# Prompt attention taken by query tile, with the compressed branch of four heads as one job and the value products a slot later

## The chip, the cores and the metric

One program on one core of a Trainium2 chip. The metric is device time in microseconds; the times below are the median of three runs and one profiled execution.

## The reference, cut to what matters

One step of a hybrid decoder layer for a prompt of 1024 tokens and a sample group. The change is in the sparse attention of the prompt (`_nsa_prompt`): 8 query heads in 2 key groups of 4, head width 64. Each head attends three ways, and the three results are added under sigmoid gates: o_c over the compressed keys (32 blocks of 32 tokens), o_s over the selected blocks (16 of 64 tokens, which here is the whole prompt), o_w over the last 512 tokens.

```python
def _masked_softmax(s, mask):
    ...
    p = jnp.exp(s - m)
    return p / jnp.maximum(jnp.sum(p, axis=-1, keepdims=True), 1e-30)
...
    o = g[:, :, 0] * o_c + g[:, :, 1] * o_s + g[:, :, 2] * o_w
```

Everything else (projections, LRU, GLA, merge, MLP) is the same before and after.

## The kernel before

Matmuls run in fp16 with each fp32 operand split into a high and a low part, so one product is three matmuls (high x high, high x low, low x high).

`prompt_attention` is a software pipeline over a list of jobs. A job is one (head, 128-token query tile i, branch): C (compressed, 4(i+1) keys), S (selected, i+1 key tiles) or W (window, up to 5 key tiles). Heads of a group are the outermost loop (hh), then query tiles i = 0..7, then the two groups g, then C, S, W: 4 x 8 x 2 x 3 = 192 jobs. Each engine walks through slots j = 0..195 in order, and in each slot does a fixed list of steps for several jobs of different age:

- PE (L1423 on): `score(j)` (two matmuls per 512 keys into one of two pairs of PSUM banks; it waits for the exponential of job j-2); six matmuls of the "fill" (L298, below); `values(j-4)` (three matmuls of 64 columns per key tile into bank 6, L1416; it waits for the low parts of the transposed probabilities and for the combination of job j-5); `turn(j-2)` (one fp32 transpose per key tile into bank 4 or 5, L1400; groups of up to four tiles take the banks in turn).
- ACT: evacuation of a finished fill chunk (L310), the first term of the combination for a C job (L1464), `turned_out(j-2)` (high part of the transposed probabilities out of PSUM, L1449), the exponential of job j (L1491), and in some slots the high split of a fill weight tile (L278).
- DVE: after every third job the factors gate / sum (L1543, L1544); `maximum(j)` (bias and row minimum, L1514 and others); `combine(j-4)` for S and W (L1554); `turned_low(j-2)` (low part, L1457); in some slots the low split of a fill weight tile (L282).
- POOL: one `guard` per three jobs (L1355), and the split of the next head's queries into high and low parts (L1346, L1349) before that head starts.

The products of C have only 4(i+1) rows, since the transposed probabilities of one head have as many partitions as there are block keys.

The fill is work of a later stage that is put between the steps: 16 weight tiles of a projection, each 3 chunks of 24 matmuls of 352 columns (1152 in all, spread evenly over the slots). One chunk accumulates in PSUM bank 7 alone, so the next chunk's first matmul waits for ACT to evacuate the last. Weights come by SP's queue (L272) two tiles ahead, and results leave by SP (L315). The stage ends when all results are stored; then the next block transposes the attention output (L1588).

## Time and profile before

| what | us |
| --- | --- |
| median of 3 runs (2073.21 to 2076.18) | 2075.61 |
| the profiled execution | 2077.82 |
| its span (first to last instruction) | 2076.0 |
| PE busy in the span | 1959.9 |
| DVE busy | 1177.6 |
| ACT busy | 820.8 |
| POOL busy | 162.0 |

The span is one execution; the time beside it is that execution's own, 1.8 us more. A matmul's shown duration contains its way through the array, so matmuls overlap in the rows: what one costs PE in a stream is the distance from its start to the next one's start. A row of the timeline that merges several instructions gives the first start and the whole length.

### The profile page before, as it was taken

Reading aid. Unit: us, or ns where it says so; the run is one execution under the profiler, and the core shown is the slowest. Engines: PE = TensorE matmul, PEld = TensorE weight load, DVE = VectorE, ACT = ScalarE, POOL = GpSimd, SP = SyncE. Lnnn points to the kernel's source line nnn. Section 1 sums busy time; section 2 is a strip of 40 time slices with the busy share of each in tenths; the row PEclk is TensorE's granted clock in tenths of the full one; section 3 lists DMA queues with packets and bytes.
Section 4 is the critical chain, followed back from the end, with each engine's and each line's share of the span. In section 5 each row is a group of like instructions: output and inputs, shape, how many; then the busy total and the mean of one; then the engine's idle time right before and its main releaser. Section 6 shows DMA issues by size and latency. Waiting matters only on the chain. (4 is left out here: it accounts for less than half of the span.)

```text
span 2076.0 us, 39573 instructions
## 1 busy us (share of the span) xinstructions
PE 1959.9 (94%) x15573; PEld 1395.0 (67%) x15573; DVE 1177.6 (57%) x2400; ACT 820.8 (40%) x1539; POOL 162.0 (8%) x232
## 2 busy tenths in 40 slices
PE   6999978799999998999999999999999999999998
PEld 5786645466666666566666666666786786687687
DVE  5330152577878785473234555576774774674684
ACT  4322233466666662472332333333323322322332
POOL 2300032201010000010011211000000000000000
PEclk9999989899999999999999999999999999999998
DMA  7712454211111103103102194201121121122112
GB/s 221 200 40 69 144 165 137 70 43 43 43 43 43 43 23 89 41 32 104 41 10 78 55 294 134 62 21 51 32 72 51 41 61 53 31 62 70 33 41 85
DMA packets 199908, 154.22 MB, mean 74 GB/s; under 512 B 10321, under 2 KB 185590, under 8 KB 199674
## 3 DMA queue, kind: packets, MB, share of 16 engines
q1 hardware_dynamic: 190522, 139.00, 22.8%
q0 software_dynamic: 4416, 10.57, 1.8%
q8 instruction: 118, 1.93, 0.4%
q10 hardware_dynamic: 4800, 2.30, 0.4%
q14 instruction: 52, 0.43, 0.1%
HBM read 124.66 MB, written 31.33 MB: 75 GB/s over the span
## 5 line engine op out<-in xcount | busy, mean ns | idle before, releaser
L226 PE MATMUL ps<-hH,wH 128*128 128x352 f16 x816 | 168.0, 315 | 3.4 <-DVE wL L176 1.9
L226 PE MATMUL ps<-hL,wH 128*128 128x352 f16 x816 | 167.7, 315 | 0.0
L226 PE MATMUL ps<-hH,wL 128*128 128x352 f16 x816 | 167.6, 315 | 0.0
L2774 PE MATMUL ps<-arena,wH 128*128 128x264 f16 x1024 | 157.2, 276 | 1.5 <-DVE wL L2912 1.5
L298 PE MATMUL ps<-hH,wH 128*128 128x352 f16 x480 | 152.0, 317 | 3.3 <-ACT cmpT L310 2.7
L298 PE MATMUL ps<-hH,wL 128*128 128x352 f16 x480 | 151.9, 317 | 0.0
L298 PE MATMUL ps<-hL,wH 128*128 128x352 f16 x480 | 151.8, 316 | 0.0
L1457 DVE SCALAR_TENSOR_TENSOR oL<-ps,oL 128x512 f16<-128x512 f32 (+7 forms) x256 | 112.1, 459 | 63.9 <-ACT oL L1449 62.4
L2753 PE MATMUL ps<-hH,wH 128*128 128x352 f16 x720 | 146.6, 313 | 1.7 <-DVE wL L2906 1.7
L2753 PE MATMUL ps<-hH,wL 128*128 128x352 f16 x720 | 146.6, 313 | 0.0
L2753 PE MATMUL ps<-hL,wH 128*128 128x352 f16 x720 | 146.6, 313 | 0.0
L205 DVE SCALAR_TENSOR_TENSOR wL<-w,wH 128x1024 f16<-128x1024 f32 x28 | 34.5, 1233 | 182.9 <-ACT wH L198 182.9
L2933 DVE TENSOR_TENSOR arena<-arena 128x1056 f32<-128x1056 f32 x32 | 40.3, 1259 | 152.9 <-ACT arena L2840 152.9
L1491 ACT ACTIVATE oL<-ps,pastat 128x640 f32<-128x640 f32 (+9 forms) x192 | 106.8, 556 | 27.0 <-DVE pastat L1514 26.7
L1449 ACT ACTIVATE oL<-ps 128x512 f16<-128x512 f32 (+7 forms) x256 | 98.5, 411 | 47.5 <-PE ps L1400 45.6
L226 PEld LDWEIGHTS ps<-hH,wH 128*128 128x128 f16 x816 | 79.7, 98 | 48.1 <-issue 3.9
L2774 PEld LDWEIGHTS ps<-arena,wH 128*128 128x128 f16 x1024 | 99.8, 98 | 17.6 <-DVE wL L2912 2.6
L226 PEld LDWEIGHTS ps<-hH,wL 128*128 128x128 f16 x816 | 80.4, 99 | 42.9
L226 PEld LDWEIGHTS ps<-hL,wH 128*128 128x128 f16 x816 | 80.3, 98 | 42.9
L1400 PE MATMUL ps<-cst,oL 128*128 128x128 f32 (+7 forms) x592 | 102.4, 283 | 5.8 <-DVE oL L1457 5.7
L2365 PE MATMUL ps<-oH,arena 128*128 128x352 f16 x576 | 102.5, 313 | 0.4 <-DVE arena L2385 0.4
L2840 ACT ACTIVATE arena<-ps 128x1056 f32<-128x1056 f32 x32 | 33.6, 1050 | 167.9 <-PE ps L2753 166.4
(466 smaller groups left out, 4131.6 us busy)
## 6 DMA issues: line engine op xcount, KB each, us to landing
w<-in_mlp_w SPq DMA_DIRECT2D x64, 512.0 KB, 4.2
w<-in_w_in SPq DMA_DIRECT2D x36, 512.0 KB, 4.6
hH<-gates SPq DMA_DIRECT2D x24, 528.0 KB, 4.4
gates<-cmpT SPq DMA_DIRECT2D x20, 528.0 KB, 3.0
paw<-in_w_in SPq DMA_DIRECT2D x16, 512.0 KB, 4.7
hL<-in_w_branch SPq DMA_DIRECT2D x24, 256.0 KB, 4.3
arena<-xTd SPq DMA_DIRECT2D x8, 528.0 KB, 7.6
fxn<-in_x_prompt SPq DMA_DIRECT2D x8, 512.0 KB, 6.0
```

Of the source, the lines that this page charges most:

```text
L205: self.k.nc.vector.scalar_tensor_tensor(self.k.wL[:, slot % 2, :, :], self.k.w32[:, slot, :, :], WS, self.k.wH[:, slot % 2, :, :], ALU.mul ...
L226: ins = nc.tensor.matmul(k.ps[:, 3 * parity + c, 0:CH], w[:, kt, :], x[:, kt, c * CH:(c + 1) * CH], start=(kt == 0 and x is inH and w is w ...
L298: ins = k.nc.tensor.matmul(k.ps[:, self.bank, 0:CH], w[:, i % 2, kt, :], x[:, kt, c * CH:(c + 1) * CH], start=(m == 0), stop=(m == 3 * KD ...
L1400: ins = nc.tensor.transpose(k.ps[0:n, 4 + bank, u * P:(u + 1) * P], prob[:, j % 3, (a + u) * P:(a + u) * P + n], k.c('ident'))
L1449: nc.scalar.activation(probH[0:n, j % 3, a:a + len(tiles), :].rearrange("p u n -> p (u n)"), k.ps[0:n, 4 + bank, 0:w], ACT.Copy, scale=PS) ...
L1457: nc.vector.scalar_tensor_tensor(at[0], k.ps[0:n, 4 + bank, 0:len(tiles) * P], PS, at[1], ALU.mult, ALU.subtract).then_inc(low_out[bank], 1)
L1491: nc.scalar.activation(prob[:, j % 3, 0:width(j)], scores(j), ACT.Exp, scale=-1.0, bias=stat[:, NEG, j % 12:j % 12 + 1], accum_out=stat[:, ...
L2365: ins = nc.tensor.matmul(k.ps[:, 3 * s + c, 0:CH], w[:, s, kt, :], x[:, 4 * z + kt, c * CH:(c + 1) * CH], start=(kt == 0 and w is wH and x ...
L2753: ins = nc.tensor.matmul(k.ps[:, 3 * p + c, 0:CH], w[:, p, kt, :], x[:, kt, c * CH:(c + 1) * CH], start=(kt == 0 and w is k.wH and x is k. ...
L2774: ins = nc.tensor.matmul(k.ps[:, 2 * (r % 4) + c, 0:N], w[:, r % 4, kt, :], x[:, c * N:(c + 1) * N], start=(kt == 0 and w is wH and part = ...
L2840: nc.scalar.activation(cols3(sq[:, i % 3, :]), dense_out(k.ps, i % 2), ACT.Relu, scale=1 / WS).then_inc(relu_made, 1)
L2933: tt(sq[:, i % 3, :], sq[:, i % 3, :], sq[:, i % 3, :], ALU.mult).then_inc(sq_made, 1)
```

## The change

- The jobs go by query tile: tile i outermost, then group g; for each (i, g) first one C job for the four heads of the group together, then S and W of each of the four heads. That is 9 jobs per (i, g) and 144 in all, in 149 slots.
- The joint C job scores each head against the 32 block keys (8 small matmuls) side by side in one bank; its maximum, subtraction, exponential and sum are taken for four heads at once (L1627 on); its probabilities are put in 128 columns (32 per head, cleared first), so that one full 128 x 128 transpose turns them, and its products use a value matrix with the four heads' copies on the diagonal (`vcH`, `vcL`): three matmuls of 128 rows and 256 columns.
- S and W of a head are a pair: their products go side by side into bank 6 in one step, and are combined at once: DVE multiplies both by their factors into a scratch tile (`combine`), and POOL adds the two halves to the output (`join`). POOL also multiplies the gates (`gate`); DVE only inverts the sums (`invert`). ACT no longer takes part in the combination.
- `values` and the combination stand at slot j-5 instead of j-4 (`LATE`), counted from the last job of the step; `turn` stays at j-2. The buffers of the transposed probabilities go by pair, two deep, their low parts in the memory of `kT`.
- The fill has 8 matmuls per slot instead of 6, from slot 4 on as before.
- At the start only tile 0 of the queries is split; POOL splits tile i+1 while tile i runs. The high and low parts of V are made in three pieces in slots 0, 3 and 8 (low a slot later) instead of ahead of the loop; the first fill weight is split after the first exponential, and DVE takes the first maximum ahead of it. POOL clears the C buffers and copies the block values four times first.

```diff
-    jobs = []
-    for hh in range(HPG):
-        for i in range(NT):
-            for g in range(G):
-                for kind in (C, S, W):
-                    first = {C: 0, S: 0, W: max(0, i - WIN // P)}[kind]
-                    jobs.append((i, g, g * HPG + hh, kind, [0] if kind == C else list(range(first, i + 1))))
-    NJ = len(jobs)
+    jobs, batches = [], []
+    for i in range(NT):
+        for g in range(G):
+            batches.append((i, g, None, [len(jobs)]))
+            jobs.append((i, g, g * HPG, C, [0]))
+            for hh in range(HPG):
+                batches.append((i, g, g * HPG + hh, [len(jobs), len(jobs) + 1]))
+                for kind in (S, W):
+                    first = {S: 0, W: max(0, i - WIN // P)}[kind]
+                    jobs.append((i, g, g * HPG + hh, kind, list(range(first, i + 1))))
+    NJ, PER_TILE = len(jobs), len(jobs) // NT
...
-    LEAD = 4
+    LEAD, LATE = 4, 5
...
+    def part_of(low, j):
+
+        whole, base = (in_kT, -o_s) if low else (low_part, 0)
+        kind, slot = jobs[j][3], (quad[j] if jobs[j][3] == C else plain[j] // 2) % 2
+        o, n = {S: (o_s, SEQ), W: (o_w, 5 * P), C: (o_c, P)}[kind]
+        return whole[:, base + o + slot * n:base + o + (slot + 1) * n].rearrange("p (t n) -> p t n", n=P)
...
+    V_TILES = (slice(0, 1), slice(1, 4), slice(4, NT))
+    V_AT = (0, 3, 8)
...
+                def gate(m):
+                    i, g, h, mine = batches[m]
+                    pool.wait_ge(inverted, m + 1)
+                    gates = k.gN[:, i, :].rearrange("p (z h) -> p z h", z=3)
+                    gates = gates[:, 0, g * HPG:(g + 1) * HPG] if h is None else gates[:, 1:3, h]
+                    fac = factors(m)
+                    nc.gpsimd.tensor_tensor(fac, gates, fac, ALU.mult).then_inc(fac_made, 1)
+                    pool.wait_ge(fac_made, m + 1)
+
+                def join(m):
+                    i, g, h, mine = batches[m]
+                    pool.wait_ge(combined, m + 1 + C_COMB)
+                    acc = oacc[:, i, h * DH:(h + 1) * DH]
+                    two = tmp[:, plain[mine[0]] // 2 % 2]
+                    settle(nc.gpsimd.tensor_tensor(acc, acc, two[:, 0], ALU.add))
+                    nc.gpsimd.tensor_tensor(acc, acc, two[:, 1], ALU.add).then_inc(joined, 1)
+                    pool.wait_ge(joined, plain[mine[0]] // 2 + 1)
...
+                settle(nc.gpsimd.memset(prob_c, 0.0))
+                pool.sem_inc(cleared, 1)
+                settle(nc.gpsimd.memset(vcH, 0.0))
+                settle(nc.gpsimd.memset(vcL, 0.0))
+                for u in range(HPG):
+                    nc.gpsimd.tensor_copy(vrep[u * NCB:(u + 1) * NCB], k.vcN[:, 8, :].rearrange("p (g n) -> p g n", g=G)).then_inc(repeated, 1)
+                    pool.wait_ge(repeated, u + 1)
...
+                for j in range(NJ + LATE):
+                    if j - 2 in quad:
+                        guard(j - 2)
+                    if j - 3 in quad:
+                        gate(batch_of[j - 3])
+                    if j - 2 in plain and j - 2 in ends_at:
+                        gate(ends_at[j - 2])
+                    if j - LATE in plain and j - LATE in ends_at:
+                        join(ends_at[j - LATE])
+                    t, step_in = j // PER_TILE + 1, j % PER_TILE
+                    if t < NT and step_in in (1, 3, 5, 7):
+                        n = (step_in - 1) // 2
+                        (high(nc.gpsimd.tensor_copy, n, t) if n < G else low(nc.gpsimd, n - G, t)).then_inc(q_made, 1)
...
+                    if kind == C:
+                        for u in range(HPG):
+                            for part, blocks in enumerate((kcH, kcL)):
+                                ins = nc.tensor.matmul(scores(j)[:, u, :], qP[:, h + u, i * P:(i + 1) * P], blocks[:, g, 0:w],
+                                                       start=(part == 0), stop=(part == 1))
...
-                def values(j):
+                def values(m):
+                    i, g, h, mine = batches[m]
+                    for j in mine:
+                        for bank, nth, _, _, _ in groups[j]:
+                            pe.wait_ge(low_out[bank], nth + 1 + C_OUT)
+                    pe.wait_ge(combined, m + C_COMB)
+                    if h is None:
+                        pe.wait_ge(vc_low, HPG)
+                        for part, v in ((False, vcH), (False, vcL), (True, vcH)):
+                            ins = nc.tensor.matmul(k.ps[:, 6, 0:HPG * DH], part_of(part, mine[0])[:, 0, :], v[:, g, :],
+                                                   start=(v is vcH and not part), stop=part)
+                        ins.then_inc(out_done, 1)
+                        return
...
+                    for z, j in enumerate(mine):
+                        tiles = jobs[j][4]
+                        for u, t in enumerate(tiles):
+                            for part, v in ((False, vH), (False, vL), (True, vH)):
+                                ins = nc.tensor.matmul(k.ps[:, 6, z * DH:(z + 1) * DH], part_of(part, j)[:, u, :], v[:, t, z, cols],
+                                                       start=(u == 0 and v is vH and not part), stop=(u == len(tiles) - 1 and part))
...
-                for j in range(NJ + LEAD):
+                for j in range(NJ + LATE):
                     if j < NJ:
                         score(j)
-                    if j >= LEAD:
+                    if LEAD <= j < NJ + LEAD:
                         fill.multiply(pe, pieces[j - LEAD])
-                        values(j - 4)
+                    if j - LATE in ends_at:
+                        values(ends_at[j - LATE])
                     if 2 <= j < NJ + 2:
...
-            def first_combine(act, j):
-                i, g, h, kind, tiles = jobs[j]
-                act.wait_ge(out_done, j + 1 + C_O)
-                act.wait_ge(fac_made, j // 3 + 1)
-                nc.scalar.activation(oacc[:, i, h * DH:(h + 1) * DH], k.ps[:, 6, 0:DH], ACT.Copy,
-                                     scale=stat[:, FAC, j % 12:j % 12 + 1]).then_inc(combined, 1)
...
+                        if j in quad:
+                            if quad[j] == 0:
+                                act.wait_ge(cleared, 1)
+                            if quad[j] >= 2:
+                                act.wait_ge(turned, groups[[c for c in quad if quad[c] == quad[j] - 2][0]][-1][2] + 1 + C_TURNED)
+                            x = prob_c[:, quad[j] % 2, :, 0:width(j)]
+                            nc.scalar.activation(x, x, ACT.Exp).then_inc(exped, 1)
+                        else:
+                            if plain[j] >= 3:
+                                act.wait_ge(turned, groups[plain_at[plain[j] - 3]][-1][2] + 1 + C_TURNED)
+                            nc.scalar.activation(prob[:, plain[j] % 3, 0:width(j)], scores(j), ACT.Exp, scale=-1.0, bias=neg(j),
+                                                 accum_out=total(j)).then_inc(exped, 1)
...
+                    if j == 0:
+                        fill.split_hi(act, 0)
+                    if j in V_AT:
+                        value_high(V_AT.index(j))
...
+                    if kind == C:
+                        n = 4 * near
+                        part = sc[:, :, w - n:w]
+                        settle(nc.vector.tensor_tensor(part, part, k.toep[:, h:h + HPG, (2 - near) * P + CB - 1::CB], ALU.add))
+                        settle(nc.vector.tensor_reduce(neg(j), sc, AX, ALU.min))
+                        if quad[j] >= 2:
+                            dve.wait_ge(turned, groups[[c for c in quad if quad[c] == quad[j] - 2][0]][-1][2] + 1 + C_TURNED)
+                        if quad[j] == 0:
+                            dve.wait_ge(cleared, 1)
+                        nc.vector.scalar_tensor_tensor(prob_c[:, quad[j] % 2, :, 0:w], neg(j).unsqueeze(2).broadcast_to([P, HPG, w]), 1e20, sc,
+                                                       ALU.min, ALU.subtract).then_inc(maxed, 1)
+                        return
...
+                def invert(m):
+
+                    mine = batches[m][3]
+                    if mine[0] in quad:
+                        dve.wait_ge(guarded, quad[mine[0]] + 1)
+                    dve.wait_ge(exped, mine[-1] + 1 + C_EXPED)
+                    nc.vector.reciprocal(factors(m), totals(m)).then_inc(inverted, 1)
+
+                def combine(m):
+                    i, g, h, mine = batches[m]
+                    dve.wait_ge(out_done, m + 1 + C_O)
+                    dve.wait_ge(fac_made, m + 1)
+                    if h is None:
+                        acc, n = oacc[:, i, g * HPG * DH:(g + 1) * HPG * DH].rearrange("p (h n) -> p h n", h=HPG), HPG
+                    else:
+                        pair, n = plain[mine[0]] // 2, 2
+                        if pair >= 2:
+                            dve.wait_ge(joined, pair - 1)
+                        acc = tmp[:, pair % 2]
+                    nc.vector.tensor_tensor(acc, k.ps[:, 6, 0:n * DH].rearrange("p (z n) -> p z n", z=n),
+                                            factors(m).unsqueeze(2).broadcast_to([P, n, DH]), ALU.mult).then_inc(combined, 1)
...
+                    if j - 2 in quad:
+                        quad_sum(j - 2)
+                    if j - 3 in quad:
+                        invert(batch_of[j - 3])
+                    if j - 2 in plain and j - 2 in ends_at:
+                        invert(ends_at[j - 2])
+                    if j - LATE in ends_at:
+                        combine(ends_at[j - LATE])
```

PE, tile i = 7: the slot in which products of C run. Before (L298 fill, L1416 products, L1400 transposes, L1391 scores):

```order
L298 MATMUL ps<-hL,wH 128x352
L298 MATMUL ps<-hH,wL 128x352
L1416 MATMUL ps<-pavch,oL 128x64
L1416 MATMUL ps<-pavcl,oL 128x64
L1416 MATMUL ps<-pavch,oL 128x64
L1400 MATMUL ps<-cst,oL 128x128 x5
L1391 MATMUL ps<-w,oH 128x512 x2
```

And now (L1499 the joint products, L1487 transposes, L1477 scores):

```order
L298 MATMUL ps<-hL,wH 128x352
L298 MATMUL ps<-hH,wL 128x352
L298 MATMUL ps<-hH,wH 128x352
L1499 MATMUL ps<-oL 128x256 x2
L1499 MATMUL ps<-oL,kT 128x256
L1487 MATMUL ps<-cst,oL 128x128 x8
L1477 MATMUL ps<-w,oH 128x512 x2
```

Three products of 64 columns for one head have become three of 256 columns for four heads, once per group and tile, and the transposes behind them are those of an S job.

ACT around a split of a fill weight (L278). Before, tile 5 (L1449 high part out, L1491 exponential, L310 evacuation of the fill, L1464 first term of the combination):

```order
L1491 ACTIVATE oL,pastat<-ps,pastat 128x640
L278 ACTIVATE wH<-paw 128x1024
L1449 ACTIVATE oL<-ps 128x512
L1449 ACTIVATE oL<-ps 128x128
L1491 ACTIVATE oL,pastat<-ps,pastat 128x24
L310 ACTIVATE cmpT<-ps,vec 128x352
L1464 ACTIVATE oacc<-ps,pastat 128x64
```

And now, tile 7 (L1549 high part out, L1589 exponential):

```order
L1549 ACTIVATE oL<-ps 128x512 x2
L1589 ACTIVATE oL,pastat<-ps,pastat 128x1024
L278 ACTIVATE wH<-paw 128x1024
L310 ACTIVATE cmpT<-ps,vec 128x352
L1549 ACTIVATE oL<-ps 128x512
L1549 ACTIVATE oL<-ps 128x128
```

The split used to stand two slots ahead of an evacuation, behind a W job's exponential; now it stands directly ahead of one, behind an S job's exponential, and the term at L1464 is gone from ACT.

## Rows read from the trace of the kernel before

**Rows 1.** The page's first line.

```profile
span 2076.0 us, 39573 instructions
```

**Rows 2.** Busy time by stretch: PE, PEld, DVE, ACT, POOL, granted clock, DMA.

```profile
380.12:392.12 12.00, 7.38 (x39) 3.91 (x40) 7.66 (x25) 5.24 (x19) 4.85 (x4) 0.50 0.24 61
392.12:785.10 392.98, 376.93 (x3980) 260.61 (x3978) 302.30 (x1066) 257.20 (x749) 32.43 (x72) 1.00 0.13 40
```

**Rows 3.** Groups by line and form, PE, 370 to 789 us: busy, mean ns.

```profile
L298 PE MATMUL ps<-hH,wH 128*128 128x352 f16 x384 | 121.0, 315 | 2.4 <-ACT cmpT L310 1.9
...
L1400 PE MATMUL ps<-cst,oL 128*128 128x128 f32 x528 | 84.7, 284 | 0.1
L1416 PE MATMUL ps<-oH,oL 128*128 128x64 f16 x1584 | 67.1, 193 | 3.4 <-DVE oacc L1554 1.7 <-DVE oL L1457 0.6 <-ACT oacc L1464 0.3
```

**Rows 4.** Timeline of PE, tile 4 to 5: start, length, line, names.

```profile
431.91 0.31 PE L298 MATMUL ps<-hH,wL 128*128 128x352 f16 x1
432.15 0.20 PE L1416 MATMUL ps<-pavch,oL 20*128 20x64 f16 x1
...
432.22 0.19 PE L1416 MATMUL ps<-pavch,oL 20*128 20x64 f16 x1
432.34 0.77 PE L1400 MATMUL ps<-cst,oL 128*128 128x128 f32 x5
...
434.38 0.60 PE L1416 MATMUL ps<-oH,oL 128*128 128x64 f16 x15
434.81 0.27 PE L1400 MATMUL ps<-cst,oL 128*20 128x128 f32 x1
...
434.98 0.31 PE L298 MATMUL ps<-hH,wH 128*128 128x352 f16 x1
...
435.72 0.31 PE L298 MATMUL ps<-hH,wL 128*128 128x352 f16 x1
436.33 0.34 PE L1416 MATMUL ps<-oH,oL 128*128 128x64 f16 x6 [0.30 <-DVE oL L1457]
```

**Rows 5.** Timeline of PE, tile 7 of the last head: the last late value step.

```profile
771.67 0.31 PE L298 MATMUL ps<-hH,wL 128*128 128x352 f16 x1
771.99 0.60 PE L1416 MATMUL ps<-oH,oL 128*128 128x64 f16 x15
```

**Rows 6.** Timeline of ACT, then PE, around a weight split in tile 7.

```profile
565.66 1.04 ACT L278 ACTIVATE wH<-paw 128x1024 f16<-128x1024 f32 x1
...
570.44 0.78 PE L1416 MATMUL ps<-oH,oL 128*128 128x64 f16 x21
571.94 0.27 PE L1400 MATMUL ps<-cst,oL 128*32 128x128 f32 x1 [0.72 <-DVE oL L1457]
572.55 0.19 PE L1391 MATMUL ps<-kcH,oH 128*128 128x32 f16 x1 [0.34 <-ACT oL L1491]
```

**Rows 7.** Timeline at the stage's start and end: PE, ACT.

```profile
380.12 0.16 PE L1391 MATMUL ps<-kcH,oH 128*128 128x4 f16 x1 [6.04 <-POOLq L1362]
...
386.52 0.50 PE L298 MATMUL ps<-hH,wH 128*128 128x352 f16 x1
...
784.98 0.31 PE L298 MATMUL ps<-hH,wL 128*128 128x352 f16 x1
...
785.33 0.55 ACT L310 ACTIVATE cmpT<-ps,vec 128x352 f32<-128x352 f32 x1 [1.57 <-PE ps L298]
```

**Rows 8.** Groups by form, ACT, 370 to 789 us.

```profile
L1449 ACT ACTIVATE oL<-ps 128x128 f16<-128x128 f32 x56 | 15.3, 273 | 1.0 <-PE ps L1400 0.9
...
L1491 ACT ACTIVATE oL<-ps,pastat 128x1024 f32<-128x1024 f32 x8 | 8.9, 1114 | 1.3 <-DVE pastat L1514 1.3
...
L1491 ACT ACTIVATE oL<-ps,pastat 128x128 f32<-128x128 f32 x16 | 5.7, 358 | 1.7 <-DVE pastat L1514 1.7
```

**Rows 9.** POOL: its guards by form, and one of them in the timeline.

```profile
L1355 POOL TENSOR_SCALAR pastat<-pastat 128x1 f32<-128x1 f32 x64 | 17.3, 270 | 356.7 <-ACT oL L1491 356.7
...
387.79 1.12 POOL L1355 TENSOR_SCALAR pastat<-pastat 128x1 f32<-128x1 f32 x1 [1.38 <-ACT oL L1491]
```

More of the change, by code:

```diff
@@ L1357, in _, with settle, guard @@
             @block.gpsimd
             def _(pool):
+                steps = [0]
+                def settle(ins):
+                    steps[0] += 1
+                    ins.then_inc(pool_step, 1)
+                    pool.wait_ge(pool_step, steps[0])
+                def guard(j):
+                    sums = totals(batch_of[j])
+                    pool.wait_ge(c_summed, quad[j] + 1)
+                    nc.gpsimd.tensor_scalar(sums, sums, 1e-30, None, ALU.max).then_inc(guarded, 1)
+                    pool.wait_ge(guarded, quad[j] + 1)
@@ L1382, in score @@
                     i, g, h, kind, tiles = jobs[j]
-                    if j % (NJ // HPG) == 0:
-                        pe.wait_ge(q_made, j // (NJ // HPG) * 4 + 1)
+                    if j and j % PER_TILE == 0:
+                        pe.wait_ge(q_made, 2 * G * (j // PER_TILE))
                     pe.wait_ge(exped, j - 1 + C_EXPED)
                     w = width(j)
-                    for a in range(0, w, 512):
-                        n = min(512, w - a)
-                        for part, (whole, blocks) in enumerate(((kH, kcH), (kL, kcL))):
-                            keys = blocks[:, g, 0:w] if kind == C else whole[:, g, kind - 1, tiles[0] * P + a:tiles[0] * P + a + n]
-                            ins = nc.tensor.matmul(scores(j)[:, a:a + n], qP[:, h, i * P:(i + 1) * P], keys, start=(part == 0), stop=(part == 1))
+                    if kind == C:
[4 more added lines that the diff above has]
+                    else:
+                        for a in range(0, w, 512):
+                            n = min(512, w - a)
+                            for part, whole in enumerate((kH, kL)):
+                                keys = whole[:, g, kind - 1, tiles[0] * P + a:tiles[0] * P + a + n]
+                                ins = nc.tensor.matmul(scores(j)[:, a:a + n], qP[:, h, i * P:(i + 1) * P], keys, start=(part == 0), stop=(part == 1))
                     ins.then_inc(scored, 1)
@@ L1472, in _, with value_high @@
                 act.sem_inc(out[1], C_OUT)
-                nc.scalar.activation(vcH[:, :], k.vcN[:, 8, :], ACT.Copy, scale=VS).then_inc(vc_high, 1)
-                for n in range(2):
-                    t = slice(n * NT // 2, (n + 1) * NT // 2)
+                def value_high(n):
+                    t = V_TILES[n]
                     nc.scalar.activation(vH[:, t, :, :], k.vN[:, t, :, :], ACT.Copy, scale=VS).then_inc(v_high, 1)
-                fill.split_hi(act, 0)
                 chunk = 0
-                for j in range(NJ + LEAD):
+                for j in range(NJ + LATE):
                     if j - LEAD in ends:
@@ L1510, in settle @@
                     dve.wait_ge(step, done[0])
-                def added_least(part, bias, least, out):
-                    return nc.vector.tensor_tensor_reduce(part, part, bias, 1.0, least, ALU.add, ALU.min, out)
                 def maximum(j):
@@ L1556, in _ @@
-                fill.split_lo(dve, 0)
-                dve.wait_ge(vc_high, 1)
-                nc.vector.scalar_tensor_tensor(vcL[:, :], k.vcN[:, 8, :], VS, vcH[:, :], ALU.mult, ALU.subtract).then_inc(v_low, 1)
-                for j in range(NJ + LEAD):
-                    if j % 3 == 1 and 1 < j < NJ + 2:
-                        factors(j - 2)
+                        settle(nc.vector.tensor_reduce(neg(j), sc[:, 0:w - n], AX, ALU.min))
+                        least = neg(j)
+                    part = sc[:, w - n:w]
@@ L1568, in _ @@
-                    if j >= LEAD and jobs[j - LEAD][3] != C:
-                        combine(j - LEAD)
+                    if j == 1:
+                        fill.split_lo(dve, 0)
+                    if j - 1 in V_AT:
+                        value_low(V_AT.index(j - 1))
+                    if j == 2:
+                        for u in range(HPG):
+                            r = slice(u * NCB, (u + 1) * NCB)
+                            dve.wait_ge(vc_high, HPG)
+                            nc.vector.scalar_tensor_tensor(vcL[r, :, u * DH:(u + 1) * DH], vrep[r], VS, vcH[r, :, u * DH:(u + 1) * DH], ALU.mult,
+                                                           ALU.subtract).then_inc(vc_low, 1)
```

164 lines of the change are left out of this document (73 added, 91 removed).

## The prediction

> **What bounds the kernel now.** I read the busy shares by stretch first, then the timeline of PE inside the stage. The changed stage is the stretch from PE's first score at 380.12 to the last fill matmul, 785.1 us, a fifth of the 2076.0 us span [rows 1, 2]. Both rows of [rows 2] say the same of the engines: after the first 12 us PE is busy for 377 of 393 us, DVE for 302, ACT for 257, POOL for 32. So PE sets the stage, but "busy" hides its waits, because a matmul is shown with its way through the array. Starts tell more. Six fill matmuls start 0.148 us apart (434.98 to 435.72 is five steps), 15 value products of 64 columns take 0.43 us (0.0287 each), a transpose 0.11, a narrow score of C 0.03 (one transpose and two scores lie between 434.81 and 434.98) [rows 4]; a wide score goes by its columns, 512/352 of 0.148 = 0.215.
>
> Counts times steps give what PE must issue: 1152 fill matmuls (three groups of 384) 170.5; transposes, 528 of full size and 64 of C, 65.1; products, 1584 and 192 of C, 51.0 [rows 3]; scores from the code's loops (176 of 512 columns, 48 each of 384 and 256, 112 of 128, 128 narrow) 60.5. That is 347 us of 405. **The other 58 us are late starts**, and going through all starts of PE in order I find them in these places:
> - The first six slots, 380.1 to 391.3: 8 us, part of it a granted clock of 0.50, the 1.2 GHz level, until 392 [rows 2].
> - A surcharge around the products of C. From the last fill matmul to the first of them 0.24 us pass instead of 0.148, and from the last of them to the next transpose 0.12 instead of 0.03 [rows 4]. All 60 after the first tile pay 0.09 to 0.10 twice, in sum 11.5 us, whether anything is late or not.
> - Value steps that wait for DVE's low parts: 0.61 us from fill to product instead of 0.148 at 435.72 [rows 4], and so on 39 times to the last, 0.32 at 771.67 [rows 5]: 9.4 us. They sit at tiles 3 to 7 above all.
> - A stall after each split of a fill weight. ACT's 1.04 us at 565.66 sets back its chain, and PE, whose 21 products from 570.44 end by 571.05, starts the next transpose 0.89 us late and the next score 0.5 us late [rows 6]: over 14 splits 14.4 us.
> - The next chunk of the fill waiting for bank 7, 5.4 us. The evacuation starts 0.35 us after a chunk's last fill matmul and takes 0.55 [rows 7], so 0.9 us must lie between two chunks.
> - Transposes that change banks, 4.8 us, and some 4 us of small change.
>
> **The change part by part.**
>
> *C on PE.* Now 64 times 2 scores, 1 transpose, 3 products: 0.06 + 0.11 + 0.086 = 0.256, in all 16.4 us. Then 16 times 8 scores, 1 transpose and 3 products of 256 columns (256/352 of 0.148 = 0.108): 0.24 + 0.11 + 0.324 = 0.674, in all 10.8. Gain 5.6 us. The other products and the fill keep their number.
>
> *The surcharge.* It stands only where a product has 4 to 32 rows, and products of S and W beside it, of 128 rows, follow the fill without it (434.38 [rows 4]). The joint products have 128 rows; so I take it as gone, 64 x 0.186 = 11.9 us. No row shows a joint product; were it the branch and not the rows that costs, 16 x 0.19 = 3.0 would stay. The Trainium skill, "TensorEngine Tiling (Array Packing)", Key Properties, says that going from one tiling mode to another drains the engine; few-row products would be such a mode, and by that rule nothing stays. The trace agrees as far as it goes: 0.09 us on the way in and again on the way out.
>
> *Value steps one slot later.* A pair's low parts are made in the slots of W+2; its products came at W+4 and now come at W+5, and a slot has two more fill matmuls (0.30 us). So a wait of at most 0.46 us [rows 4] is covered: 9.4 us gone. Bound: none of it, if DVE is late by a slot. It costs no buffer: products stand ahead of the transposes that feed the same buffer in PE's own order. Nor the tail: the last products end within a few us of the last fill matmul, while the stage waits for evacuation and store.
>
> *Start.* Before PE's first score POOL subtracts 64x1024; now 64x512 in front of the same score. DVE's first maximum no longer stands behind the weight split. Against that ACT waits for four copies by POOL, and V's pieces land between slots. Added up op by op, PE starts 1.9 us sooner than 380.12, and the first fill matmul comes 2 us sooner than 386.52 [rows 7]. Gain 2.2, bounds 0 and 4. The low clock covers about the same work.
>
> *Waits for bank 7.* Chunks now end every third slot. Between two of them lie 0.22 us of scores and transposes at tile 0, 0.44 at tile 1, 0.66 at tile 2 where no products fall in between; with 0.9 needed, less the 0.15 of the last matmul, some 0.5, 0.35 and 0.15 us are lost per end: 4 us for the stage, gain 1.4.
>
> *Splits.* All of them now stand in the slot of the third S job, behind its exponential and ahead of an evacuation (the order above). At tile 0 ACT needs, from the end of that slot, 0.27 until it sees the transpose, 0.27 for it, 0.46 for the exponential with its sum, 1.0 for the split, 0.65 for the evacuation and its signal [rows 6 to 8]: 2.6 us; PE gets to the next chunk after 1.5. It loses 1.1. At tile 7 ACT needs 3.8 (its exponential alone is 1.11 [rows 8]), PE 3.1: 0.7. The tiles between lie at 0.6 to 1.0, and 14 splits give 10.8. DVE's own split, a slot later, delays a maximum and adds 3 by the same adding-up. So 13.8 stay of 14.4. Bounds: 6 if ACT catches up in the longer slots, 20 if both delays add.
>
> *DVE, ACT and POOL.* ACT loses the 64 first terms and 48 each of transfers and exponentials; DVE combines 64 pairs instead of 128 terms and inverts without gating. Both had 77% and 65% of the stretch and get less. POOL gets, per pair, one product and two sums; a guard on it takes 0.27 us [rows 9], so with signals some 1.1 us per two slots of 1.4 us or more: hidden. Its cover is the 3 slots from inversion to combination; if that is gone, PE waits for the combination in bank 6.
>
> *What I can't see:* twice the waits ahead of a pair's products, the three-step maximum of a joint job, a hand-over between DVE and POOL. No row shows them. Bounds 0 and 10 (0.15 us for each of 64 pairs, the size of a surcharge [rows 4]); I take 3.
>
> **Sum.** -5.6 - 11.9 - 9.4 - 2.2 - 1.4 - 0.6 + 3 = -28.1 us. The profiled execution took 2077.8 us, 1.8 of it outside the span; it gives 2049.7. The median of the runs lies 2.2 below it: 2075.6 - 28.1 = 2047.5, so 2048. With the bounds: all favourable, -5.6 - 11.9 - 9.4 - 4 - 1.4 - 8.4 = -40.7, 2035; half of the late value steps kept, 3 of the surcharge, splits at 20 and unseen costs at 10, no gain at the start: about -5, 2071.
>
> **The rivals.**
> 1. *The waits only move.* DVE and ACT hold the pace at tiles 5 to 7, and PE, no longer stopped at the products, is stopped at a score or a transpose instead. For it: these tiles have the late value steps, and S's transfer and exponential now fall in one slot, where C used to lie between. Against it: slots are longer by two fill matmuls, and DVE has less to do. The 9.4 stay and the unseen costs double: -15.7, 2060.
> 2. *Splits hardly cost.* ACT has room at most tiles and the 13.8 become 5: -37, 2039.
> 3. *POOL becomes the bound; slower than before.* The Trainium skill, "GPSIMD Engine Reference", Engine selection, advises against two-input element work there (about twice VectorE's time). In a half tile (one group of a tile) POOL has 14 small operations and two query splits, about 2.4 us. PE needs 13.5 us for a half tile at tile 0 (10.7 for its 72 fill matmuls, the rest for its own work and the waits above), 15.5, 18 and 20.5 at tiles 1 to 3, and up to 28. At 0.27 us and 0.1 for a signal POOL needs 7.6. One guard took 1.12 us, beside a DVE split [rows 9]; were all at 1.2, POOL would need 20.6, and lose 2 x (7.1 + 5.1 + 2.6 + 0.1) = 30 us: that is where it eats the gain. At 1.4 it needs 23.4, losing 2 x (9.9 + 7.9 + 5.4 + 2.9 + 0.4) = 53: 2100. Against it: the mean of 64 is 0.27, the long one collided. [...]
> 4. *It doesn't do what it says:* the joint products drain PE as the small ones did and the later step saves nothing. Then -5.6 - 8.9 - 2.2 - 1.4 + 3 = -15: still faster.
>
> **How the numbers follow.** The forecast has 0.62 (2041 to 2056), rival 1 and 4 together 0.18 (2056 to 2068), rival 2 0.11 (2034 to 2041), rival 3 0.09, half of it within 4 us of before. A range of 2036 to 2064 leaves out the slow rival, the upper end of the first and the lower of the second, two in ten. A measurement here can tell about 0.2%, 4 us, from no change: faster 0.91, same 0.04, slower 0.05.
>
> **What would show it.** In the changed profile: the stage from first score to last fill matmul near 377 us; value products of C starting 0.15 us after the fill; no value step late for DVE's low parts; a stall of 0.6 to 1.1 us ahead of the fill after each L278, with ACT's evacuation as its releaser; POOL's sums near 0.3 us and no wait of DVE for POOL that ends last. Wrong it would be if PE's waits for exponentials (ACT) grew beyond 15 us, if a joint product started 0.09 us late, or if DVE waited for POOL's factors.

## The result and the profile after

The changed kernel takes 2029.2 us (median of 4 runs, 2023.2 to 2031.8) where the kernel before took 2074.7 in runs beside it: a ratio of 0.9777, 95% interval 0.9754 to 0.98, so some 45 us less. The direction was as forecast; the time lies 7 us below the range's lower end of 2036. The profiled execution took 2028.94 us; the page's first line, which answers to [rows 1]:

```profile
span 2027.2 us, 38711 instructions
```

The stage by stretch, as in [rows 2] (elapsed, then busy time of PE, PEld, DVE, ACT, POOL, granted clock, DMA share and GB/s):

```profile
377.18:388.00 10.82, 6.87 (x37) 3.92 (x38) 7.76 (x27) 6.70 (x20) 7.68 (x13) 0.50 0.49 128
388.00:738.30 350.30, 344.85 (x3766) 256.80 (x3765) 262.26 (x811) 209.69 (x530) 81.19 (x245) 1.00 0.15 44
```

From the first score to the last fill matmul the stage took 404.9 us and takes 361.0. That is the gain: 43.9 of the 48.8 us by which the two spans differ. POOL is busy 2.4 times as long, and DVE 40 us less. DVE's share of the second stretch hardly moves, though: 302.30 of 392.98 us before, 77%, and 262.26 of 350.30, 75%.

The start and the end of the stage on PE (timeline rows, as in [rows 7]):

```profile
377.18 0.19 PE L1470 MATMUL ps<-kcH,oH 128*128 128x4 f16 x1 [4.03 <-POOL oH L1391]
...
380.85 0.40 PE L1477 MATMUL ps<-w,oH 128*128 128x128 f16 x2 [1.50 <-ACT oL L1589]
...
382.96 0.40 PE L1477 MATMUL ps<-w,oH 128*128 128x128 f16 x2 [1.50 <-ACT oL L1589]
383.15 0.50 PE L298 MATMUL ps<-hH,wH 128*128 128x352 f16 x1
...
738.18 0.31 PE L298 MATMUL ps<-hH,wL 128*128 128x352 f16 x1
```

PE's wait for the queries fell from 6.04 to 4.03 us; two scores behind it now wait 1.5 us each for an exponential.

What PE waits for from the first score to the last fill matmul. First the kernel before (what waits, what it waited for, line; us in total, times, longest):

```profile
PE ps L1391 <- ACT oL L1491: 8.5, 11, 3.0
PE ps L1391 <- POOLq L1362: 6.0, 1, 6.0
PE ps L1400 <- DVE oL L1457: 5.7, 9, 0.7
PE ps L298 <- ACT cmpT L310: 1.9, 8, 0.3
PE ps L1416 <- DVE oacc L1554: 1.7, 9, 0.2
PE ps L1416 <- DVE oL L1457: 0.6, 2, 0.3
PE ps L1416 <- ACT oacc L1464: 0.3, 1, 0.3
```

And the changed kernel:

```profile
PE ps L298 <- ACT cmpT L310: 4.6, 12, 0.6
PE ps L1470 <- POOL oH L1391: 4.0, 1, 4.0
PE ps L1477 <- ACT oL L1589: 3.0, 2, 1.5
PE ps L1477 <- ACT oL L1585: 0.9, 1, 0.9
```

Every wait for DVE is gone, and of those for ACT's exponentials only the start's are left. The view counts a wait only once PE has run empty; so, as in the prediction, I also go through the starts of PE and sum how far each lies beyond the step of the instruction ahead of it. "First slots" are slots 0 to 7; "small" are single delays up to 0.11 us; "bank 7" are delays of a fill matmul behind a score (in e6_order, below, behind a transpose); "other waits" is the rest.

| stage by starts, us | issue work | first slots | small | bank 7 | other waits |
| --- | --- | --- | --- | --- | --- |
| before | 346.5 | 8.9 | 20.1 | 5.4 | 24.5 |
| changed | 341.0 | 8.2 | 4.6 | 8.5 | 0.0 |

(The rows add up to the last product, 0.6 and 1.3 us behind the last fill matmul.)

Joint products and the step behind them, which answer to [rows 4]; then the neighbourhood of a weight split, which answers to [rows 6] (ACT, then PE):

```profile
613.17 0.31 PE L298 MATMUL ps<-hH,wH 128*128 128x352 f16 x1
613.32 0.38 PE L1499 MATMUL ps<-oL 128*128 128x256 f16 x2
613.54 0.27 PE L1499 MATMUL ps<-oL,kT 128*128 128x256 f16 x1
613.64 0.82 PE L1487 MATMUL ps<-cst,oL 128*128 128x128 f32 x6
...
615.91 1.07 ACT L278 ACTIVATE wH<-paw 128x1024 f16<-128x1024 f32 x1
616.86 0.56 ACT L310 ACTIVATE cmpT<-ps,vec 128x352 f32<-128x352 f32 x1
...
616.58 0.81 PE L1477 MATMUL ps<-w,oH 128*128 128x512 f16 x4
617.48 0.32 PE L298 MATMUL ps<-hH,wH 128*128 128x352 f16 x1
```

The joint products start 0.15 us behind the fill and the transposes 0.10 behind the last of them: no surcharge. Behind the split ACT's evacuation ends at 617.42. The four scores at 616.58 (two of 512 columns, two of 256) take 0.65, so the fill was due at 617.23; it starts 0.25 us late, when bank 7 is free.

### The profile page after: what moved, and what is told of

Read it like the earlier page. It is cut to its first block and busy times, and to the rows that moved or that the text cites. A ratio compares the mean times of both kernels' runs of the same rounds, so it can differ in the third digit from the quotient of the medians.

```text
span 2027.2 us, 38711 instructions
## 1 busy us (share of the span) xinstructions
PE 1927.0 (95%) x15381; PEld 1390.6 (69%) x15381; DVE 1136.3 (56%) x2148; ACT 772.2 (38%) x1319; POOL 213.0 (11%) x415
## 5 line engine op out<-in xcount | busy, mean ns | idle before, releaser
L298 PE MATMUL ps<-hH,wH 128*128 128x352 f16 x480 | 151.9, 317 | 6.3 <-ACT cmpT L310 5.4
L298 PE MATMUL ps<-hH,wL 128*128 128x352 f16 x480 | 151.8, 316 | 0.0
L298 PE MATMUL ps<-hL,wH 128*128 128x352 f16 x480 | 151.5, 316 | 0.0
L1556 DVE SCALAR_TENSOR_TENSOR kT<-ps,oL 128x512 f16<-128x512 f32 (+3 forms) x208 | 99.1, 502 | 67.8 <-ACT oL L1549 67.3
L1549 ACT ACTIVATE oL<-ps 128x512 f16<-128x512 f32 (+3 forms) x208 | 86.5, 449 | 123.2 <-PE ps L1487 123.1
L226 PEld LDWEIGHTS ps<-hH,wH 128*128 128x128 f16 x816 | 80.1, 99 | 49.2 <-issue 4.4
L2902 PE MATMUL ps<-arena,wL 128*128 128x264 f16 x512 | 99.5, 276 | 0.0
L2881 PEld LDWEIGHTS ps<-hH,wH 128*128 128x128 f16 x720 | 70.4, 98 | 38.7 <-DVE wL L3034 2.1
```

The costliest lines, as they stand in the source:

```text
L226: ins = nc.tensor.matmul(k.ps[:, 3 * parity + c, 0:CH], w[:, kt, :], x[:, kt, c * CH:(c + 1) * CH], start=(kt == 0 and x is inH and w is w ...
L298: ins = k.nc.tensor.matmul(k.ps[:, self.bank, 0:CH], w[:, i % 2, kt, :], x[:, kt, c * CH:(c + 1) * CH], start=(m == 0), stop=(m == 3 * KD ...
L1549: nc.scalar.activation(part_of(False, j)[:, a:a + len(tiles), :].rearrange("p u n -> p (u n)"), k.ps[:, 4 + bank, 0:w], ACT.Copy, scale=PS ...
L1556: nc.vector.scalar_tensor_tensor(at[0], k.ps[:, 4 + bank, 0:len(tiles) * P], PS, at[1], ALU.mult, ALU.subtract).then_inc(low_out[bank], 1)
L2881: ins = nc.tensor.matmul(k.ps[:, 3 * p + c, 0:CH], w[:, p, kt, :], x[:, kt, c * CH:(c + 1) * CH], start=(kt == 0 and w is k.wH and x is k. ...
L2902: ins = nc.tensor.matmul(k.ps[:, 2 * (r % 4) + c, 0:N], w[:, r % 4, kt, :], x[:, c * N:(c + 1) * N], start=(kt == 0 and w is wH and part = ...
```

## The experiments

Device time moves by some us from run to run, and the profiled runs reach the stage at 371.7 to 395.5 us through unchanged code. So each kernel has its ratio to the kernel before, measured beside it, and its stage from first score to last fill matmul.

| kernel | ratio [95%] | stage | first slots | small | bank 7 | other waits |
| --- | --- | --- | --- | --- | --- | --- |
| before | 1 | 404.9 | 8.9 | 20.1 | 5.4 | 24.5 |
| e1_rows | 0.9959 [0.9942, 0.9976] | 396.5 | 7.6 | 8.8 | 6.8 | 27.2 |
| e2_late | 1.001 [0.9984, 1.0036] | 403.2 | 7.5 | 18.8 | 6.7 | 25.6 |
| e3_split | 0.9999 [0.9982, 1.0016] | 404.5 | 7.8 | 20.3 | 6.1 | 24.4 |
| e8_three | 0.9946 [0.9926, 0.9967] | 394.8 | 7.4 | 9.9 | 8.8 | 24.0 |
| e9_nolow | 0.9945 [0.9931, 0.9959] | 389.7 | 7.8 | 20.1 | 5.4 | 10.6 |
| changed | 0.9777 [0.9754, 0.98] | 361.0 | 8.2 | 4.6 | 8.5 | 0.0 |
| e4_early | 0.9774 [0.9742, 0.9805] | 359.6 | 7.9 | 4.7 | 3.7 | 3.4 |
| e5_split | 0.9738 [0.9704, 0.9772] | 356.6 | 8.0 | 4.4 | 4.5 | 0.0 |
| e6_order | 0.9761 [0.9724, 0.9797] | 360.9 | 8.5 | 4.5 | 1.2 | 6.9 |
| e7_pool | 0.9756 [0.9722, 0.979] | 360.8 | 8.0 | 4.6 | 8.5 | 0.0 |
| e12_both | 0.978 [0.9735, 0.9825] | 357.6 | 8.2 | 4.7 | 3.0 | 1.8 |

(e10_eight and e11_six spread the fill otherwise, so their stages do not compare; they stand below.)

In the kernel before, the granted clock of 0.50 lasted 12.0 us from the first score [rows 2], in the five of the table that are made from it 10 us. Its first slots took 8.9 us, theirs 7.4 to 7.8, though no edit takes a step out of them. So some 1 us of each stage difference to the kernel before goes with the clock and is not the edit's.

### Parts of the change put into the kernel before

**e1_rows**, few rows or the branch:

```diff
         def turned_rows(j):
-            return width(j) if jobs[j][3] == C else P
+            return P
```

> The kernel before, with the transposes of C and its products on 128 rows instead of 4 to 32 (the block values stand in 128 rows, zero from row 32 on; one buffer of probabilities is cleared ahead of each head). The work of PE is the same in number and columns. Theory 1, few rows cost TensorE a delay on the way in and out: the 0.24 us from fill to product becomes 0.15, the 0.12 us from product to transpose 0.03; with two delays for each of 64 jobs the gain is 11.9 us, with the third one that the changed kernel's trace suggests (0.056 us at the second transpose or score behind them) 15.5. Rival, the delay belongs to the branch (another bank, other weights) and not to the rows: gain 0. Rival, the delay goes but the waits for DVE and ACT take it: delays gone in the trace, gain under 4.

The stage is 8.4 us shorter, and the time 0.4%. PE around products of C, to be read beside the first rows of [rows 4]:

```profile
445.16 0.31 PE L298 MATMUL ps<-hH,wL 128*128 128x352 f16 x1
...
445.31 0.19 PE L1416 MATMUL ps<-pavch,oL 128*128 128x64 f16 x1
...
445.37 0.19 PE L1416 MATMUL ps<-pavch,oL 128*128 128x64 f16 x1
445.43 0.74 PE L1400 MATMUL ps<-cst,oL 128*128 128x128 f32 x5
```

Same products, same columns: 0.15 and 0.06 us where 0.24 and 0.12 stood. It is the rows. Small delays fall by 11.3 us, but 4.1 come back as waits (2.7) and at bank 7 (1.4), so neither 11.9 nor 15.5 was realised, nor the third case's "under 4".

**e2_late**, the later value step alone:

```diff
-    LEAD = 4
+    LEAD, LATE = 4, 5
...
-                        values(j - 4)
+                    if j >= LATE:
+                        values(j - LATE)
```

> The kernel before, with value products and combination one slot later (job j-5 instead of j-4), nothing else. Theory, the late value steps were covered by one slot: the 39 waits of products for DVE's low parts go, gain 9.4 us, and up to 4 more if some of the stall behind the splits (a product that waits) goes with them. Rival, the waits only move to transposes and scores: the waits ahead of products go in the trace, the time falls by under 4 us.

The time does not change, and of the 1.7 us by which the stage is shorter 1.4 lie in the first slots. What PE waits for in its stage:

```profile
PE ps L1416 <- DVE oacc L1555: 8.1, 12, 1.1
PE ps L1391 <- POOLq L1362: 6.1, 1, 6.1
PE ps L298 <- ACT cmpT L310: 4.3, 20, 0.4
PE ps L1391 <- ACT oL L1492: 4.3, 4, 2.5
PE ps L1400 <- DVE oL L1458: 3.3, 10, 0.4
...
```

Low parts are no longer waited for at products; the products wait for DVE's combination of the job before them instead (8.1 us where 1.7 stood). The rival holds in its price, under 4 us. It is wrong in the place: the waits stay at the products and get another releaser.

**e3_split**, the splits a slot later:

```diff
-    split_at = {(last[i - 2] if i >= 2 else 0) + 2: i for i in range(1, NF)}
+    split_at = {(last[i - 2] if i >= 2 else 0) + 3: i for i in range(1, NF)}
```

> The kernel before, with the splits of fill weights one slot later on ACT and on DVE, nothing else. Theory, the 14 us behind splits come from ACT's first term of the combination, which stands in the chain behind DVE's half of the split: one slot later that half no longer lies ahead of the factors; gain 7 to 11 us. Rival, the split costs ACT's 1.04 us wherever it stands (13.8 of 14.4 us stay, as the prediction had it): gain 0 to 1, or a loss where the split now meets an evacuation.

Nothing gained. Yet the stalls moved, nearly all to one place, the products (22.8 of 24.4 us). ACT, DVE and PE at tile 4:

```profile
531.43 1.07 ACT L278 ACTIVATE wH<-paw 128x1024 f16<-128x1024 f32 x1
...
534.47 1.22 DVE L282 SCALAR_TENSOR_TENSOR wL<-paw,wH 128x1024 f16<-128x1024 f32 x1
...
536.93 0.28 DVE L1554 SCALAR_TENSOR_TENSOR oacc<-ps,pastat,oacc 128x64 f32<-128x64 f32 x1
...
537.36 0.60 PE L1416 MATMUL ps<-oH,oL 128*128 128x64 f16 x15 [1.40 <-DVE oacc L1554]
```

ACT caught up within two slots. DVE's half (L282) stood ahead of a W job's maximum and a combination, and PE stood still for 1.4 us. The first term on ACT is thus not the cause, and the stall follows DVE.

**e8_three**, the three edits together.

> The kernel before, with three edits together: C on 128 rows, value products one slot later, splits one slot later. Theory, surcharge, late value steps and split stalls are separate losses that add: the sum of the three single gains, 28 to 36 us if each comes out as its theory has it; what is left to the changed kernel is then C's fewer products (5.6), the start (2 to 3) and a few us. Rival, the late steps and the splits are one loss seen twice: the three together gain 5 us or more less than the sum of the single ones.

The stage is 10.1 us shorter, far from the 28 of the theory; the single ones gave 8.4 + 1.7 + 0.4. They add, but only because two of them are nothing. "Other waits" stay at 24 to 27 us in all four kernels, wherever the edits put them. That looks like an engine which lacks that time, and in [rows 2] DVE is the next after PE. DVE in the kernel before, ahead of the late steps of [rows 6]:

```profile
567.22 1.16 DVE L1457 SCALAR_TENSOR_TENSOR oL<-ps,oL 128x512 f16<-128x512 f32 x2 [1.18 <-ACT oL L1449]
568.29 1.22 DVE L282 SCALAR_TENSOR_TENSOR wL<-paw,wH 128x1024 f16<-128x1024 f32 x1
569.43 0.17 DVE L1543 RECIPROCAL pastat<-pastat 128x3 f32<-128x3 f32 x1
```

Its half of the split stands directly ahead of the factors.

**e9_nolow** puts that to the test:

```diff
-                    if j - 1 in split_at:
+                    if j - 1 in split_at and split_at[j - 1] < 2:
                         fill.split_lo(dve, split_at[j - 1])
+                    elif j - 1 in split_at:
+                        dve.wait_ge(fill.hi, split_at[j - 1] + 1)
+                        dve.sem_inc(fill.lo, 1)
```

> The kernel before without DVE's half of the fill's weight splits from the third tile on (the low parts of the first two stay in their buffers, so the fill's result is not the reference's); ACT's half and all waits stay. In the trace of the kernel before, 1.22 us of DVE's half stand directly ahead of the factors and of a maximum, 14 times, and PE is 0.9 to 1.8 us late one to three slots after each; some 20 us of the stage lie there. Theory, it is DVE that can't make up its half: the stage shrinks by 12 to 18 us. Rival, it is ACT's half (1.04 us): it shrinks by under 3.

Other waits fall by 13.9 us and the stage by 15.2, 1.1 of it in the first slots (the time falls by 8.5 to 14.3 us, by its interval). The place of [rows 6], tile 7, once more:

```profile
558.88 0.78 PE L1416 MATMUL ps<-oH,oL 128*128 128x64 f16 x21
559.49 0.27 PE L1400 MATMUL ps<-cst,oL 128*32 128x128 f32 x1
559.85 0.19 PE L1391 MATMUL ps<-kcH,oH 128*128 128x32 f16 x1
```

The transpose that had started 0.89 us late is on time, and the score is 0.25 late instead of 0.5. That 0.25 is left with ACT's half still there. So the stall needs DVE's half. That ACT's has no share in it is not shown: in the rows above, DVE stood idle for 1.18 us for ACT's transfer before its own half began, and no run leaves out ACT's half alone.

### What in the new order absorbs it

**e10_eight** lengthens the slots of the old order, **e11_six** shortens those of the new one:

```diff
-    pieces = [3 * NF * CHUNK // NJ] * NJ
+    pieces = [8] * (3 * NF * CHUNK // 8) + [0] * (NJ - 3 * NF * CHUNK // 8)
```

> The kernel before with eight fill matmuls in a slot instead of six, so that the fill is used up after 144 of the 192 jobs and the last 44 slots have none. Theory, two more matmuls a slot (0.30 us) give DVE and ACT the time to make up a split and a late low part: from slot 8 to 147 the waits of over 0.1 us, those for bank 7 left out, fall from 19.2 us to under 7, and the last 44 slots pay with new waits. Rival, it is the order of the jobs and their joining that takes the load off, not the slot's length: 15 us or more stay. Of the whole time nothing is claimed; it may go either way by 10 us.

> The changed kernel with six fill matmuls in a slot instead of eight; what is left of the fill, 288 matmuls, runs alone behind the attention, so the stage is longer by the chunks' ends at least. Theory of the slot's length: from slot 8 to 147 waits of over 0.1 us, those for bank 7 left out, appear where the changed kernel has none, 10 us or more, behind the splits and at products for low parts. Rival, the joined jobs have taken so much from DVE and ACT that six are enough: under 4 us.

| other waits, slots 8 to 147 (new order 8 to 142), us | 6 fill matmuls a slot | 8 |
| --- | --- | --- |
| jobs by head, C of each head | 19.2 | 7.0 |
| jobs by tile, C joint, S and W combined in pairs | 5.2 | 0.0 |

(The upper row's slots are three of the four heads, the lower row's the whole list; each has all eight tiles.) Both matter. Two more fill matmuls take 12.2 us of waits from the old order, the value steps that were late for low parts among them (two are left), with the products where they were. The new jobs take 14.0 at six a slot; the 5.2 left lie between the theory of e11_six (10 or more) and its rival (under 4). Each alone is not enough: e10_eight as a whole is slower, at 2094.5 us (1.011 [1.0074, 1.0146]), since its last 44 slots have no fill and some 35 us of late starts. Part of these is the clock. The two stretches, up to the last fill matmul and behind it (columns as in [rows 2]):

```profile
390.70:714.31 323.61, 317.69 (x3257) 221.90 (x3256) 231.65 (x799) 200.16 (x576) 28.59 (x56) 1.00 0.16 48
713.58:806.19 92.61, 67.58 (x728) 46.84 (x726) 70.02 (x259) 55.70 (x170) 3.11 (x15) 0.85 0.02 7
```

The granted clock has a mean of 0.85 in the second, where PE is busy for 67.58 of 92.61 us.

e11_six takes 2042.8 us (0.9848 [0.9814, 0.9882]) with its fill's last 288 matmuls alone at the end.

### Parts of the changed kernel taken back or moved

**e4_early** (LATE = 4, nothing else):

```diff
-    LEAD, LATE = 4, 5
+    LEAD, LATE = 4, 4
```

> The changed kernel, with value products and combination at j-4 as before, nothing else. Theory, the later slot is worth in the new order about what it was reckoned at in the old: loss 6 to 12 us against the changed kernel, and waits of products for DVE's low parts come back. Rival, the order by tile with two more fill matmuls a slot covers the low parts anyway: loss under 2 us. Third case, a pair's products wait for POOL's factors or for the combination, and the loss is over 15 us.

The rival holds: the ratio is the same, and the stage even 1.4 us shorter. 3.4 us of waits appear, while products that now fall between chunks cover 4.8 us at bank 7. The "one slot later" of this change is worth nothing here, with eight fill matmuls a slot.

**e5_split** (the splits at + 4 instead of + 2):

> The changed kernel, with the splits of fill weights two slots later on ACT and DVE, so that none stands directly ahead of an evacuation. Theory, the 13 stalls of 0.25 us ahead of the fill from tile 3 on are the split's delay of an evacuation: they go, gain 3 to 4 us, and the 0.4 us longer ones at tiles 0 to 2 shrink too, 1 to 2 us more. Rival, the split then delays a transpose or a score instead: gain 0 to 1.

What PE waits for:

```profile
PE ps L1470 <- POOL oH L1391: 4.0, 1, 4.0
PE ps L1477 <- ACT oL L1589: 3.0, 2, 1.5
PE ps L298 <- ACT cmpT L310: 2.7, 8, 0.5
PE ps L1477 <- ACT oL L1585: 0.9, 1, 0.9
```

The stage is 4.4 us shorter, 4.0 of it at bank 7: so much did ACT's halves cost the changed kernel. With a median of 2025.4 us it has the lowest ratio and the shortest stage of all, though its interval overlaps the changed kernel's; the difference between these two rests on the traces.

**e6_order** (that, and in slots which start a chunk the fill last):

> As the one with splits two slots later, and in slots that begin a chunk of the fill the eight matmuls stand behind the transposes instead of ahead of the products, so that more lies between a chunk's end and the next one's start. Theory, the waits for bank 7 at tiles 0 to 2 (some 5 us) go: 5 to 9 us less than the changed kernel in all. Rival, products and transposes then come sooner and wait for DVE and ACT, and their results come later to the others: no gain over the later splits alone.

The waits at bank 7 fall from the 4.5 us of e5_split to 1.2 (four at tile 0, now behind transposes), and 6.9 us of others come, 5.6 of them transposes that wait for DVE's low parts:

```profile
PE ps L1487 <- DVE kT L1559: 5.6, 10, 1.1
...
```

So the fill ahead of products and transposes is DVE's cover. **e12_both**, e4 and e5 together:

> The changed kernel with the splits two slots later and with value products and combination back at j-4. The first alone took 4.4 us off the stage, the second alone 1.4. If both add, the stage takes 355 us instead of 361; if the later split needs the later products (a split that now stands a slot before a product's low parts), it takes 357 to 360.

357.6 us: they don't add.

**e7_pool** (two more additions per pair on POOL, between the two real ones):

> The changed kernel, with two extra additions on POOL for each of the 64 pairs ahead of the two real ones (into a tile that nobody reads), 0.32 us each: the work of the joining doubled. Theory, POOL is hidden: 0 within 1 us. Rival, POOL's time counts since DVE reuses its scratch tile only after POOL's sum: a loss of 5 us or more, up to 64 x 0.64 = 41.

POOL's busy time in the stage rises to 129.9 us from 88.9, and the stage stays:

```profile
371.69:732.51 360.82, 351.35 (x3800) 260.51 (x3801) 270.05 (x838) 216.68 (x550) 129.90 (x381) 0.99 0.16 47
```

## Why the prediction fell short

The gain was put at 28 us; the last fill matmul came 46.8 us sooner, 2.9 of it by an earlier first score. Of the some 19 us between the two, 9 lie in the splits and the waits for bank 7, 4 in the surcharge and 3 in the unseen costs. The terms one by one:

- *C on PE*: 5.6 forecast, 5.5 measured (346.5 to 341.0). Right.
- *The surcharge*: 11.9 forecast; small delays fell by 15.5. The mechanism was right, as e1_rows shows, and the two delays that were priced measured 0.097 and 0.090, as forecast. Not priced were 0.010 at the second product and 0.022 at the second transpose: it starts 0.165 us behind the first, and 0.143 behind products of 128 rows. That is some 0.22 a job, 14 us. Another 0.034 at that transpose stand behind all products of 64 columns, S and W too, and not behind the joint ones of 256 columns (0.109 there): 2 us for 64 jobs. The prediction filed both under transposes that change banks and let them stay; but the fifth transpose of a job, which does change banks, starts 0.109 behind the fourth, on its step. In the old kernel 4.1 us of the removal came back as waits; in the new one "other waits" are at 0.0. The Trainium skill, "TensorEngine Tiling (Array Packing)", Key Properties, states that changing the tiling mode drains TensorE. The 0.097 us in and 0.090 out, gone at 128 rows, agree with that if a product of few rows is such a mode, which no run here shows.
- *Late value steps*: 9.4 forecast and 9.3 gone. But the step that gave the reason failed. The prediction has the later slot cover them; e2_late shows that it only turns them into waits for the combination, and e4_early that the changed kernel does without it. The two extra fill matmuls, named there as half of the cover, leave two of them by themselves (e10_eight), and with the new jobs none is left. The rival "the waits only move" was true of the old order, and not of the new one.
- *Splits*: the largest miss, and the step that failed. 13.8 of 14.4 us were to stay, since ACT's 1.04 us was taken for the cause and the analysis followed ACT's chain; DVE's half was added at 3. In the kernel before it is DVE's half that the stalls can't do without, 1.22 us directly ahead of factors, maximum or combination: 13.9 us of waits go with it (e9_nolow). Longer slots and the new jobs hide all of that: no wait of PE for DVE is left. What remained is ACT's half ahead of an evacuation, as the prediction had it, with the releaser it had named, but 0.25 us each at tiles 4 to 7, where the sum had 0.6 to 1.0, and some 4 us in all (e5_split). The rival "splits hardly cost", at 0.11, was the right one, at 2039 still 10 us short.
- *Waits for bank 7*: 4 us forecast, with the splits' 13.8 beside them; measured for both together 8.5. With the splits moved away 4.5 are left, at tiles 0 to 2 (e5_split), so the 4 was right.
- *Unseen costs*: 3 forecast, none found.
- *Start*: 2.2 forecast. PE's first wait fell by 2.0 [rows 7], as reckoned; the 0.7 by which the first slots fell is less than they differ by between kernels that start alike. Right.
- *POOL*: hidden, as forecast. Its sums take 0.32 us; doubling their number changes nothing. The Trainium skill, "GPSIMD Engine Reference", Engine selection, has two-input work at about twice VectorE's time. On 128x64 the traces have 0.32 us for a sum on POOL and 0.28 for DVE's multiply-add at L1554 before, which is another operation and reads PSUM; a factor of two does not show at this size.

After the last fill matmul the spans differ by another 2.0 us, in unchanged code. No run here explains that; unchanged code differs by more between executions.

What stays open: what in the new jobs hides the splits and the late low parts. It is not that DVE has more room. e11_six, slots 8 to 142:

```profile
390.98:686.00 295.02, 290.83 (x3325) 219.32 (x3323) 246.82 (x784) 197.22 (x497) 79.60 (x236) 1.00 0.14 42
```

DVE is busy for 84% of this stretch, and PE waits 5.2 us; in the old order it is 77% with 19.2 us [rows 2], and 72% with 7.0 in e10_eight. The 48 small C jobs that are gone, the combination of pairs (128 terms of 0.28 us have become 64 of 0.29 and 16 of 0.42), POOL's part in it and the products a slot later stand together in the new order, and no run takes them apart at six a slot.

## What to carry to other kernels

When an edit removes a wait and the sum of the other waits stays the same while they change place, look for an engine that can't make up a burst in time, even at 77% busy; here a 1.2 us operation placed in order ahead of short steps on DVE showed up as PE waiting one to three slots later, with ACT, DVE or the low parts named by turns. A later step alone did not hide it: the waits got another releaser. More filler work per slot and the regrouped jobs each took 12 to 14 us out of 19, and together all; the engine's busy share did not tell which would, at 72% and 84%. And to test which half of a pair of operations costs, leave one out, and better each in turn, before costing either by its chain.

## What the runs showed of the hardware

- Three products with 4 to 32 rows between matmuls with 128 cost 0.097 us on the way in, 0.010 at the second of them, 0.090 on the way out to a transpose of full size, and 0.022 at the transpose after that; with 128 rows all four are gone, at the same columns (e1_rows).
- The second fp32 transpose behind products of 64 columns starts 0.143 us after the first where the step is 0.109; behind joint products of 256 columns it is on the step (the kernel before and the changed one).
- A POOL product of 128x4 took 1.22 us once, where 16 of them have a mean of 0.26; it ran beside a weight split on DVE (the changed kernel's timeline). It is the collision of [rows 9] again, and PE didn't wait for it:

```profile
384.44 1.22 DVE L282 SCALAR_TENSOR_TENSOR wL<-paw,wH 128x1024 f16<-128x1024 f32 x1
...
384.50 1.22 POOL L1416 TENSOR_TENSOR pastat<-gN,pastat 128x4 f32<-128x4 f32 x1 [0.36 <-DVE pastat L1656]
```

- The granted clock was 0.50 (the 1.2 GHz level) for 10.8 us from the first score, which PE had waited 4.0 us for, and 12.0 before, behind a wait of 6.0; it rose some 5 us behind the first fill matmul in both.
